# A two-part hybrid encoder layer on eight cores: a new order of the steps, and the residual added by the DMA engines

## The chip, the cores and the metric

The kernel runs on all 8 cores of one Trainium2 chip. Each core runs the same program on its own share of the batch. The metric is device time in microseconds (us) of the slowest core; lower is better.

## What is computed

One layer of a streaming encoder for a prompt (4 sequences of 8192 rows of 1024) and a sample of 32 short streams (32 rows each). Cut to what matters:

```python
h = rms_norm(x, g_pre) * (1 + scale) + shift
z, xbc, dt_raw, u, v, gt = split(h @ w_in)                 # 5648 columns
xbc = silu(causal_conv(xbc))                               # width 4; then x (16 heads x 64), B, C
dt = softplus(dt_raw + dt_bias)                            # exp, then ln
y = ssd_scan(x, dt, a, B, C, state)                        # chunked scan: exp of sums of dt * a
ssd_out  = (y + d_skip * x) * silu(z)
gmlp_out = silu(gt) * u * (W_s @ layer_norm(v) + b_s)
mix = concat(ssd_out, gmlp_out) @ w_out
out = x + gate * rms_norm(mix, g_post)                     # x is the residual
```

The outputs are `out` for prompt and sample, the last convolution rows, the scan's states, and the normalised v rows of the sample.

## The kernel before

Each core takes half a sequence (its own rows, `xc`, 4096 rows = n = 16 tiles of 256) and one sample tile of 128 rows. A core also runs the first half of its sequence (`xp`, "F" tiles) for the scan's state alone. The program has two parts.

Part 1 is a loop `for k in range(n + LAG)` (LAG is 2) over `part1(k)`. A step k convolves and scans tile k of F and, two tiles behind, does the gMLP branch for tile m = k - 2 of M (the core's own rows). Part 2 is a loop over i = 1..16 of `part2(i)`: convolution of M tile i, the scan of M tile i - 1, and the output projection of the tile before. It has two halves, `half(0, ...)` and `half(1, ...)`, one per 128 rows. `last_of_part1()` is the passage between the parts, written out by hand; `tail()` is the end.

The order is a list. `make_plan` writes steps such as `("xb", g, t)`; each engine's program (`pe_prog` and so on) walks the whole list and runs what is its own. So an engine runs its instructions strictly in the list's order, and engines meet only at semaphores. What matters of a step is thus its place among the steps of the same engine. The names that the change touches:

- `xb` (TensorE, L959): 16 matmuls of one pair of convolution channels into `psX`. `xa` (ScalarE, L1259): two evictions of it into `acc`. `tp` (VectorE, L1488): six taps of 0.4 us each that add to `acc` from `psX`; the next `xb` waits for them. `sl` (ScalarE, L1281): SiLU of `acc`. There are 5 or 6 such pairs t for a tile.
- `g`, `u`, `z` (TensorE, L923): 16 matmuls each into one of two banks `psG`, which all of `g`, `u`, `z`, `tr`, `tf`, `tx`, `tb`, `cb`, `dt`, `cu`, `sg` take in turn, so each waits for the eviction of the one two before it. `ge`, `ze` (ScalarE, L1335, L1346): SiLU out of `psG`. `ue` (VectorE, L1533): product with u. `v` (TensorE, L982), `vs` (VectorE, L1543), `vn` (ScalarE, L1357, and GpSimd): layer norm. `mx`, `me`: spatial mixing through `psQ` and its product.
- `dt` (TensorE, L996), `dq` (VectorE, L1581, L1585), `dp` (ScalarE, L1287 Exp and L1289 Ln, then VectorE, L1598, L1601), `cu` (TensorE, L1008 to L1020), `ce` (ScalarE, L1301, L1304, Exp): the step sizes dt and the decays.
- `tr` and `ev`: transposes of the next tile's rows and their eviction. `hu` of part 1 (VectorE, L1510) and of part 2 (VectorE, L1515, ScalarE, L1379 into `Hbf`): the state.
- Part 2: `m2` (GpSimd, L849), `sg` (TensorE, L1120, fills both `psG` banks), `ew` (ScalarE, L1388, two Exps into `EW`), `em` (GpSimd, L860, a mask product on `EW`), `ym` (TensorE, L1130 to L1139), `ye` (VectorE, L1688), `zs` (L1667), `o` (TensorE, L1155, the output projection in four quarters into `psO`), `oe` (its end), `shd` (GpSimd, L866, decay of the four sample states), `hc` (GpSimd, L780, a small copy).
- `oe` before: ScalarE squares `psO` into `tmpo` (L1396), VectorE L1696, GpSimd's power (L875), VectorE writes `tmpo` = `psO` * rstd * gate (L1700), GpSimd adds `tmpo` to `res` (L878) and issues the store of `res` (L880). `res` was loaded with the rows of x by a DMA that SyncE issued at `("o", ..., 0)` (L702).

ScalarE needs a table load (ACT_TABLE_LOAD, put in by the compiler ahead of the activation) when its function is not in the table that it holds. In the trace such a load stands ahead of Exp after SiLU, and ahead of SiLU after Exp; Identity, Copy and Square never have one.

On ScalarE, step k of part 1 runs before the change: xa0, ge0, bt, sq, sl0, xa1, vn0, **ge1, dp, xa2, ce, ev, sl1**, sq, sl2, xa3, ge2, ev, vn1, xa4, sl3, ge3, sl4. A half of part 2 runs: bt, xa, sl, xa, **ew0, ew1, hu, oe, sl, xa, ze, ze, sl**.

## Time and profile before

| | |
|---|---|
| time, median of 3 runs | 1582.01 us (1580.62 to 1751.29) |
| the profiled execution | 1582.45 us |
| its span, slowest core (core 1) | 1580.8 us (cores 1569.7 to 1580.8) |
| TensorE busy | 1426.9 us, 90% |
| VectorE busy | 1017.2 us, 64% |
| ScalarE busy | 861.0 us, 54% |
| GpSimd busy | 630.9 us, 40% |
| granted TensorE clock, mean | 0.954 |
| DMA | 144.82 MB, mean 92 GB/s |

The span is the time from the first to the last instruction of the slowest core. Part 1 fills it to about 740 us, the passage between the parts to about 865 us, part 2 to about 1475 us, and the rest is the sample tile and the tail. "Busy" of an engine is the time in which it ran an instruction; idle time of an engine that is not the last to be waited for costs nothing.

### The profile page before, as it was taken

Reading aid. Unit: us, or ns where it says so; the run is one execution under the profiler, and the core shown is the slowest. Engines: PE = TensorE matmul, PEld = TensorE weight load, DVE = VectorE, ACT = ScalarE, POOL = GpSimd, SP = SyncE. Lnnn points to the kernel's source line nnn. Section 1 sums busy time; section 2 is a strip of 40 time slices with the busy share of each in tenths; the row PEclk is TensorE's granted clock in tenths of the full one; section 3 lists DMA queues with packets and bytes.
Section 4 is the critical chain, followed back from the end, with each engine's and each line's share of the span. In section 5 each row is a group of like instructions: output and inputs, shape, how many; then the busy total and the mean of one; then the engine's idle time right before and its main releaser. Section 6 shows DMA issues by size and latency. Waiting matters only on the chain.

```text
span 1580.8 us, 34423 instructions; the slowest of 8 cores (1569.7 to 1580.8 us)
## 1 busy us (share of the span) xinstructions
PE 1426.9 (90%) x11958; PEld 1006.6 (64%) x11958; DVE 1017.2 (64%) x2076; ACT 861.0 (54%) x1489; POOL 630.9 (40%) x478
## 2 busy tenths in 40 slices
...
GB/s 248 195 183 170 67 62 80 101 103 107 108 108 93 71 80 81 81 54 68 67 68 141 68 81 81 67 69 81 81 80 54 69 81 81 81 81 74 28 63 107
DMA packets 75735, 144.82 MB, mean 92 GB/s; under 512 B 9613, under 2 KB 46487, under 8 KB 75567
## 3 DMA queue, kind: packets, MB, share of 16 engines
...
q14 instruction: 67, 0.55, 0.1%
...
## 4 chain that ended last, share of the span: by engine, by line
PE 62%; DVE 14%; issue 8%; ACT 7%; POOL 5%; DMA 3%; SPq 0%; DVEq 0%; ACTq 0%; POOLq 0%
PE psX L959 15%; PE psO L1155 15%; PE psG L923 12%; DVE acc L1488 6%; PE psO L982 5%; POOL EW L860 3%; DVE tmpo L1700 3%; ACT EW L1388 2%; DMA wx<-w_in 2%; PE psG L1028 2%; PE psG L1120 2%; ACT L1287 1%; POOL small L875 1%; ACT acc L1259 1%; DVE xs L1419 1%
## 5 line engine op out<-in xcount | busy, mean ns | idle before, releaser
L1488 DVE SCALAR_TENSOR_TENSOR acc<-psX,smallc,acc 128x256 f32<-128x256 f32 (+1 forms) x1092 | 443.4, 472 | 79.9 <-ACT acc L1259 79.9
L959 PE MATMUL psX<-hT,wx 128*128 128x259 bf16 (+1 forms) x2912 | 371.3, 283 | 54.6 <-DVE acc L1488 47.7
L959 PEld LDWEIGHTS psX<-hT,wx 128*128 128x128 bf16 x2912 | 285.1, 101 | 128.6 <-issue 66.8
L1259 ACT ACTIVATE acc<-psX,smallc 128x256 f32<-128x256 f32 (+1 forms) x364 | 198.6, 558 | 221.5 <-PE psX L959 219.9
L860 POOL TENSOR_TENSOR EW<-EW,mCBT 128x1024 bf16<-128x1024 bf16 x66 | 139.6, 2126 | 205.4 <-ACT EW L1388 205.4
L755 POOL TENSOR_TENSOR small<-small,smallc 128x2 f32<-128x2 f32 (+1 forms) x33 | 23.0, 697 | 346.4 <-DVE small L1429 346.4
L923 PE MATMUL psG<-hM,wu 128*128 128x256 bf16 (+1 forms) x1088 | 126.7, 270 | 11.2 <-ACT sgt L1335 6.4
L923 PE MATMUL psG<-hM,wg 128*128 128x256 bf16 (+1 forms) x1088 | 127.2, 271 | 9.7 <-DVE bufC L1533 7.7
L1155 PE MATMUL psO<-wout,gC 128*128 128x512 bf16 x528 | 130.5, 392 | 4.2 <-DVE tmpo L1700 4.2
L923 PE MATMUL psG<-hT,wz 128*128 128x256 bf16 (+1 forms) x1088 | 128.3, 272 | 1.4 <-ACT bufB L1346 1.1
L1281 ACT ACTIVATE bufA<-acc 128x512 bf16<-128x512 f32 (+1 forms) x132 | 81.9, 621 | 84.0 <-DVE acc L1488 83.5
L831 POOL TENSOR_TENSOR vhat<-vhat,gvBb 128x1024 bf16<-128x1024 bf16 x33 | 70.6, 2140 | 140.5 <-ACT vhat L1357 140.5
L1155 PE MATMUL psO<-wout,bufB 128*128 128x512 bf16 x528 | 126.5, 384 | 0.0
L849 POOL TENSOR_TENSOR M<-DA,cmB 128x1024 bf16<-128x1024 f32 x66 | 124.0, 1903 | 0.7
L923 PEld LDWEIGHTS psG<-hM,wu 128*128 128x128 bf16 x1088 | 101.4, 98 | 31.5 <-issue 16.2
L982 PE MATMUL psO<-wv,hM 128*128 128x512 bf16 x528 | 119.3, 379 | 0.0
L923 PEld LDWEIGHTS psG<-hM,wg 128*128 128x128 bf16 x1088 | 102.6, 98 | 21.5 <-issue 10.3
L923 PEld LDWEIGHTS psG<-hT,wz 128*128 128x128 bf16 x1088 | 101.8, 98 | 18.0 <-issue 3.3
L878 POOL TENSOR_TENSOR res<-res,tmpo 128x1024 f32<-128x1024 f32 x33 | 77.6, 2353 | 50.6 <-DVE tmpo L1700 50.6
L1155 PEld LDWEIGHTS psO<-wout,gC 128*128 128x128 bf16 x528 | 51.5, 101 | 56.5 <-issue 11.3
L1155 PEld LDWEIGHTS psO<-wout,bufB 128*128 128x128 bf16 x528 | 50.9, 99 | 56.8 <-issue 3.2
L982 PEld LDWEIGHTS psO<-wv,hM 128*128 128x128 bf16 x528 | 50.4, 98 | 54.6
...
## 6 DMA issues: line engine op xcount, KB each, us to landing
xin<-xp SPq DMA_DIRECT2D x32, 512.0 KB, 4.4
xin<-xc SPq DMA_DIRECT2D x32, 512.0 KB, 4.3
res<-xc SPq DMA_DIRECT2D x32, 512.0 KB, 4.5
yc<-res POOLq DMA_DIRECT2D x32, 512.0 KB, 3.9
...
ht_scr<-hM SPq DMA_DIRECT2D x16, 512.0 KB, 2.8
gc_scr<-bufC SPq DMA_DIRECT2D x16, 512.0 KB, 2.7
hT<-ht_scr SPq DMA_DIRECT2D x16, 512.0 KB, 4.0
```

What stands on the lines that cost most here:

```text
L831: e.tensor_tensor(out=vhat[j][:], in0=vhat[j][:], in1=gvB[:], op=ALU.mult).then_inc(vg_full, 1)
L849: e.tensor_tensor(out=M2[:, hh * 8:(hh + 1) * 8, :], in0=DA[:, 16 * ch + 8 * hh:16 * ch + 8 * hh + 8][:, :, None].to_broadcast([128, 8, 128]),
L860: e.tensor_tensor(out=EW[:, hh * 8:(hh + 1) * 8, :], in0=EW[:, hh * 8:(hh + 1) * 8, :], in1=mCBT[:, hh:hh + 1, :].to_broadcast([128, 8, 12 ...
L878: e.tensor_tensor(out=res[m % 2][:], in0=res[m % 2][:], in1=tmpo[:], op=ALU.add).then_inc(res_sum, 1)
L923: r = e.matmul(psG[slot][:, c * TS:(c + 1) * TS], lhsT=w_[:, kc, (2 * t + c) * 128:(2 * t + c + 1) * 128], rhs=h[:, kc, c0:c0 + TS], start ...
L959: r = e.matmul(dst, lhsT=wx[:, kc, (2 * t + c) * 128:(2 * t + c + 1) * 128], rhs=hT[g % 2][:, kc, 4:132] if g == 2 * n else hT[g % 2][:, k ...
L982: r = e.matmul(psO[:, cbk * 512:(cbk + 1) * 512], lhsT=hM[s % 2][:, kc, j * 128:(j + 1) * 128], rhs=wv[:, kc, cbk * 512:(cbk + 1) * 512], ...
L1155: r = e.matmul(psO[:, cbk * 512:(cbk + 1) * 512], lhsT=src[:, kc % 8, j * 128:(j + 1) * 128], rhs=wout[:, kc, cbk * 512:(cbk + 1) * 512], ...
L1259: e.activation(out=dst, in_=src, func=AF.Identity, scale=cw[:, i, 3:4], bias=cb[:, i:i + 1]).then_inc(acc_full, 1)
L1281: e.activation(out=dst, in_=acc[m % 2][:, :, 0:W], func=AF.Silu).then_inc(conv_out, 1)
L1488: op = e.scalar_tensor_tensor(out=dst, in0=src, scalar=cw[:, i, k:k + 1], in1=dst, op0=ALU.mult, op1=ALU.add)
L1700: e.scalar_tensor_tensor(out=tmpo[:], in0=psO[:], scalar=small[:, 26:27], in1=GG[v][:], op0=ALU.mult, op1=ALU.mult).then_inc(o_free, 1)
```

## The change

Two things. The order in the list is new in all its passages. And the residual: SyncE's DMA at `("o", ..., 0)` copies the rows of x from the input straight to the output, both in DRAM; VectorE writes `psO` * rstd * gate into `res`, with a wait for the store of two tiles before; GpSimd's addition is gone, and its store accumulates onto the rows in DRAM. ScalarE's square in `oe` waits for the square before it in place of the addition. Cut where steps move without meaning for an engine's own order:

```diff
         mn = m_ok(m + 1)
         mp1 = 0 <= m - 1 < n
+        add(ct(0), "xa", g, ct(0, 1))
+        add(ml, "ge", m, 0)
         add(scan, "tf", fp, 0)
         add(ct(0), "xb", g, ct(0, 1))
+        add(mp1, "mx", m - 1, 1)
+        add(scan, "xd", fp, 0)
         add(scan, "hd", fp)
...
         add(ml, "v", m, 0)
         add(ct(0), "sl", g, ct(0, 1))
+        add(ct(1), "xa", g, ct(1, 1))
         add(ml, "u", m, 0)
         add(ml, "vs", m, 0)
         add(ml, "ue", m, 0)
-        add(ct(1), "xa", g, ct(1, 1))
+        add(conv or ml, "dt", k)
+        add(conv or ml, "dq", k)
         add(scan, "ms", fp)
         add(ml, "vn", m, 0)
         add(ct(1), "xb", g, ct(1, 1))
-        add(scan, "hu", fp)
         add(f_ok(fn), "xs", "F", fn)
-        add(conv or ml, "dt", k)
-        add(conv or ml, "dq", k)
         add(ml, "g", m, 1)
-        add(ml, "ge", m, 1)
         add(ct(1), "tp", g, ct(1, 1))
         add(conv or ml, "dp", k)
-        add(k == GATE_AT(n), "gt", 0)
+        add(ml, "ge", m, 1)
         add(ct(2), "xb", g, ct(2, 1))
+        add(scan, "hu", fp)
         add(conv or ml, "cu", k)
         add(ct(2), "xa", g, ct(2, 1))
+        add(ct(1), "sl", g, ct(1, 1))
         add(conv or ml, "ce", k)
-        add(f_ok(fn), "tr", "F", fn, 0)
-        add(ml, "u", m, 1)
+        add(k == GATE_AT(n), "gt", 0)
         add(ml, "ue", m, 1)
         add(f_ok(fn), "ev", "F", fn, 0)
         add(ct(2), "tp", g, ct(2, 1))
-        add(ct(1), "sl", g, ct(1, 1))
+        add(f_ok(fn), "tr", "F", fn, 0)
         add(k < 2, "ws", k, 0)
+        add(ml, "u", m, 1)
         add(f_ok(fn), "tr", "F", fn, 1)
...
+        add(ct(4), "tp", g, ct(4, 1))
         add(ml, "ge", m, 3)
-        add(ct(4), "tp", g, ct(4, 1))
         add(ml, "g", m, 3)
+        add(ct(4), "sl", g, ct(4, 1))
+        add(ml, "mx", m, 0)
         add(mn, "tr", "M", m + 1, 1)
+        add(ml, "u", m, 3)
         add(mn, "ev", "M", m + 1, 1)
         add(ml, "ue", m, 3)
         add(ml, "me", m, 0)
-        add(ml, "u", m, 3)
-        add(ct(4), "sl", g, ct(4, 1))
-        add(ml, "mx", m, 0)
...
@@ last_of_part1 @@
-            ("g", s, 0), ("ge", s, 0), ("xb", n + 1, 0), ("xa", n + 1, 0), ("vn", s, 0), ("u", s, 0), ("ue", s, 0),
-            ("z", 0, 0), ("ze", 0, 0), ("tp", n + 1, 0), ("g", s, 1), ("ge", s, 1), ("sl", n + 1, 0),
...
+            ("me", m, 1), ("cu", k + 1), ("xb", n + 1, 0), ("xa", n + 1, 0), ("ce", k + 1), ("g", s, 0),
+            ("ge", s, 0), ("z", 0, 0), ("u", s, 0), ("ze", 0, 0), ("tp", n + 1, 0), ("ue", s, 0),
+            ("xb", n + 1, 1), ("g", s, 1), ("vn", s, 0), ("ue", s, 1), ("sl", n + 1, 0), ("xa", n + 1, 1),
+            ("u", s, 1), ("z", 0, 1), ("ge", s, 1), ("tp", n + 1, 1), ("ue", s, 2), ("sl", n + 1, 1),
...
@@ half, in part2 @@
             add(s_, "mz", a, j)
+            add(i == n and j == 0, "shd")
+            add(s_, "ew", a, j, 0)
+            add(s_, "em", a, j, 0)
             add(s_, "sg", a, j, 0)
-            add(s_, "ew", a, j, 0)
-            add(i == n and j == 0, "shd")
-            add(s_, "zs", a, j)
+            conv(p + 1, "sl")
             add(o_, "o", c, t, 3)
-            add(s_, "ms", a, j)
-            add(s_, "sg", a, j, 1)
             add(s_, "ew", a, j, 1)
             add(s_, "em", a, j, 1)
+            add(s_, "zs", a, j)
+            add(s_, "ms", a, j)
+            add(j == 1 and i < n, "hc", n + i + 1)
+            add(s_, "sg", a, j, 1)
             add(s_, "hu", a, j)
             add(o_, "oe", c, t)
+            conv(p + 2, "xb", "xa")
...
             add(s_ and a < n, "m2", *nxt)
-            conv(p + 1, "sl")
-            add(i == 1 and j == 0, "gg")
             conv(p + 2, "tp")
             add(s_, "ye", a, j, 0)
...
             add(zv and zs_[0] is not None, "z", i, zs_[0])
             add(zv and zs_[0] is not None, "ze", i, zs_[0])
+            add(s_, "ym", a, j, 0)
             add(zv and j == 0, "gl", i)
-            add(s_, "ym", a, j, 0)
+
+            add(s_, "ym", a, j, 1)
+            conv(p + 2, "sl")
+            add(s_, "ye", a, j, 1)
             for z_ in zs_[1:]:
                 add(zv and z_ is not None, "z", i, z_)
                 add(zv and z_ is not None, "ze", i, z_)
-
-            add(s_, "ye", a, j, 1)
-            add(s_, "ym", a, j, 1)
-            conv(p + 2, "sl")
...
@@ sp_prog @@
-                    src, row = (xsm, 0) if s == n else (xc, s * 256 + j * 128)
+
+                    src, dst, row = (xsm, ysm, 0) if s == n else (xc, yc, s * 256 + j * 128)
                     if m > 2:
                         e.wait_ge(d_y[m % 2], 16 * ((m - 1) // 2))
-                    e.dma_start(out=res[m % 2][:], in_=src[row:row + 128, :]).then_inc(d_res[m % 2], 16)
+                    e.dma_start(out=dst[row:row + 128, :], in_=src[row:row + 128, :]).then_inc(d_res[m % 2], 16)
...
@@ pool_prog @@
-                    e.tensor_tensor(out=res[m % 2][:], in0=res[m % 2][:], in1=tmpo[:], op=ALU.add).then_inc(res_sum, 1)
-                    e.wait_ge(res_sum, m)
-                    e.dma_start(out=dst[row:row + 128, :], in_=res[m % 2][:]).then_inc(d_y[m % 2], 16)
+                    e.dma_start(out=dst[row:row + 128, :], in_=res[m % 2][:], accum_op=ALU.add).then_inc(d_y[m % 2], 16)
...
@@ act_prog @@
                     if m > 1:
-                        e.wait_ge(res_sum, m - 1)
+                        e.wait_ge(ssq2, m - 1)
...
@@ dve_prog @@
                     e.wait_ge(rstd2, m)
-                    e.scalar_tensor_tensor(out=tmpo[:], in0=psO[:], scalar=small[:, 26:27], in1=GG[v][:],
+                    if m > 2:
+                        e.wait_ge(d_y[m % 2], 16 * ((m - 1) // 2))
+                    e.scalar_tensor_tensor(out=res[m % 2][:], in0=psO[:], scalar=small[:, 26:27], in1=GG[v][:],
                                            op0=ALU.mult, op1=ALU.mult).then_inc(o_free, 1)
```

On ScalarE, step k of part 1 then runs: xa0, ge0, bt, sq, sl0, xa1, vn0, **dp, ge1, xa2, sl1, ce, ev**, sq, sl2, xa3, ge2, ev, vn1, xa4, sl3, ge3, sl4. A half of part 2 runs: bt, xa, sl, xa, **ew0, sl, ew1, hu, oe, xa, ze, sl, ze**. TensorE's order changes in part 1 from "ms, xb1, dt, g1" to "dt, ms, xb1, g1" and from "g3, tr, u3, mx0" to "g3, mx0, tr, u3"; in part 2 from "z, ym0, z, ym1" to "z, ym0, ym1, z". VectorE's order in part 1 changes from "hu, xs, dq, tp1, dp, ce" to "dq, xs, tp1, dp, hu, ce"; in part 2 it stays: tp, lx, mc, tp, zs, hu, oe, tp, ye, ye.

## Rows read from the trace of the kernel before

**Rows 1.** Busy time per stretch, core 1: stretch, length, PE, PEld, DVE, ACT, POOL, clock, DMA.

```profile
360.00:400.00 40.00, 37.59 (x347) 28.84 (x345) 30.53 (x69) 24.44 (x44) 10.78 (x11) 1.00 0.36 103
...
720.00:760.00 40.00, 33.40 (x281) 24.64 (x279) 25.66 (x57) 17.23 (x30) 8.01 (x9) 0.96 0.14 45
...
1000.00:1040.00 40.00, 39.31 (x330) 26.79 (x328) 28.54 (x53) 25.13 (x40) 25.96 (x17) 1.00 0.23 80
```

**Rows 2.** Chain that ended last, one half of part 2: start us, length us, what.

```profile
1096.94 1.96 PE psX L959 x16
...
1111.82 1.47 POOL EW L860
...
1113.91 0.57 POOL small L875
...
1114.57 1.28 DVE tmpo L1700
1115.85 1.97 DVE acc L1488 x5
...
1117.96 1.96 PE psX L959 x16
```

**Rows 3.** Timeline of ScalarE (ACT) in the same half: start us, length us.

```profile
1107.15 1.28 ACT L1388 ACT_TABLE_LOAD   x1 [1.90 <-PE psG L1120]
1108.45 1.08 ACT L1388 ACTIVATE EW<-psG 128x512 bf16<-128x512 f32 x2
1109.76 1.09 ACT L1388 ACTIVATE EW<-psG 128x512 bf16<-128x512 f32 x2 [0.23 <-PE psG L1120]
...
1112.79 0.19 ACT L1396 ACTIVATION_READ_ACCUMULATOR tmpo<-psO 128x1 f32 x1
1113.00 1.28 ACT L1281 ACT_TABLE_LOAD   x1
1114.29 0.63 ACT L1281 ACTIVATE bufA<-acc 128x512 bf16<-128x512 f32 x1
```

**Rows 4.** One line each: ScalarE's table loads ahead of Exp in both parts.

```profile
L1287 ACT ACT_TABLE_LOAD  x19: 1283/1283/1283, 71.7 to 798.1; - x19
...
L1388 ACT ACT_TABLE_LOAD  x32: 1283/1283/1283, 845.3 to 1530.3; - x32
```

**Rows 5.** Timeline of TensorE (PE), end of one step k and middle of the next.

```profile
640.54 1.91 PE L923 MATMUL psG<-hM,wu 128*128 128x256 bf16 x16 [0.39 <-ACT sgt L1335]
...
660.43 1.95 PE L959 MATMUL psX<-hT,wx 128*128 128x259 bf16 x16 [1.15 <-DVE acc L1488]
662.69 0.41 PE L1008 MATMUL psG<-dtw,cmF 128*128 128x64 f32 x2 [0.31 <-DVE dtw L1601]
...
664.67 0.60 PE L923 MATMUL psG<-hM,wu 128*128 128x256 bf16 x4 [0.26 <-ACT EX L1304]
```

**Rows 6.** Timeline of ScalarE in the same step k.

```profile
657.29 1.20 ACT L1357 ACTIVATE vhat<-psO,small 128x1024 bf16<-128x1024 f32 x1
659.38 0.60 ACT L1335 ACTIVATE sgt<-psG 128x512 bf16<-128x512 f32 x1 [0.89 <-PE psG L923]
659.99 1.28 ACT L1287 ACT_TABLE_LOAD   x1
...
664.16 0.22 ACT L1301 ACTIVATE exF<-psG 128x64 f32<-128x64 f32 x1 [1.11 <-PE psG L1020]
```

**Rows 7.** Timeline of TensorE in the passage between the parts.

```profile
817.39 1.86 PE L923 MATMUL psG<-hM,wg 128*128 128x128 bf16 x16 [6.90 <-DVE bufC L1533]
```

**Rows 8.** Timeline of GpSimd (POOL): the decay of the sample states.

```profile
1509.02 7.47 POOL L866 TENSOR_TENSOR SH<-SH,totS 128x1024 f32<-128x1024 f32 x4
```

**Rows 9.** Chain that ended last, in the tail.

```profile
1539.12 2.37 POOL res L878
```

**Rows 10.** DMA issues (KB each, median us to landing): the stores of the output.

```profile
yc<-res POOLq DMA_DIRECT2D x32, 512.0 KB, 3.9
```

**Rows 11.** Timeline of SyncE's (SP) issues in the same half as rows 2.

```profile
1109.57 0.38 SPq L702 DMA_DIRECT2D res<-xc  x1
```

More of the change, by code:

```diff
@@ L79, in part1 @@
         mp1 = 0 <= m - 1 < n
+        add(ct(0), "xa", g, ct(0, 1))
+        add(ml, "ge", m, 0)
         add(scan, "tf", fp, 0)
         add(ct(0), "xb", g, ct(0, 1))
+        add(mp1, "mx", m - 1, 1)
+        add(scan, "xd", fp, 0)
         add(scan, "hd", fp)
-        add(scan, "xd", fp, 0)
-        add(ct(0), "xa", g, ct(0, 1))
-        add(mp1, "mx", m - 1, 1)
-        add(ml, "ge", m, 0)
         add(scan, "xd", fp, 1)
-        add(ct(0), "tp", g, ct(0, 1))
-        add(mp1, "me", m - 1, 1)
         add(scan, "tf", fp, 1)
@@ L93, in part1 @@
         add(scan, "tb", fp)
+        add(ct(0), "tp", g, ct(0, 1))
+        add(mp1, "me", m - 1, 1)
         add(scan, "bt", fp)
@@ L130, in part1 @@
         add(full, "v", m, 1)
+        add(ct(3), "xb", g, ct(3, 1))
         add(ct(2), "sl", g, ct(2, 1))
         add(ct(3), "xa", g, ct(3, 1))
-        add(ct(3), "xb", g, ct(3, 1))
         add(ml, "g", m, 2)
@@ L139, in part1 @@
         add(ml, "ge", m, 2)
-        add(ct(3), "tp", g, ct(3, 1))
-        add(ml, "ue", m, 2)
         add(mn, "ev", "M", m + 1, 0)
@@ L144, in part1 @@
         add(k < 2, "ws", k, 2)
+        add(ct(3), "tp", g, ct(3, 1))
+        add(ml, "ue", m, 2)
         add(ct(4), "xb", g, ct(4, 1))
```

34 lines of the change are left out of this document (15 added, 19 removed).

## Prediction

> **What bounds the kernel now.** I read the busy times by stretch first. In the steady stretch of part 1 TensorE is busy 37.6 of 40 us, in that of part 2 39.3 of 40, with the granted clock at 1.00, the upper of its two levels [rows 1]. So little can be won in either loop, and any delay that reaches TensorE is lost whole. ScalarE is busy 24.4 to 25.1 of 40: it has room on average, but not necessarily at the place where its result is awaited.
>
> Then the chain that ended last. In a half of part 2 it doesn't run over TensorE alone: from `ew1` it goes to GpSimd's mask product `em1`, GpSimd's power, VectorE's end of the output projection (L1700), five convolution taps, and the next `xb` [rows 2]. This loop closes 21.02 us after the `xb` before it (1096.94 to 1117.96). TensorE waits only a few tenths there, so two loops of nearly one length lie side by side: TensorE's own work, and this chain through ScalarE, GpSimd and VectorE. In part 1 the waits are small ones on TensorE: 1.15 us for taps, 0.31 for `dp`, 0.26 for `ce`, 0.39 for `ge3` [rows 5].
>
> Last, the table loads. Each costs 1283 ns, without spread: 19 ahead of `dp`, 32 ahead of `ew` [rows 4], and as many for the way back to SiLU. A load is issued after the wait of its own activation, not during it: ahead of `ew0` ScalarE idles 1.90 us for `sg` and only then loads [rows 3]. So a load adds to the way of the step in front of which it stands.
>
> **The change in part 2.** Before, `ew0, ew1, hu, oe` run on the Exp table and `sl, xa, ze, ze, sl` on the SiLU table: two loads per half. The new order has `sl` between `ew0` and `ew1`: ew0, load, sl, load, ew1, then hu, oe, xa, load, ze. That is four. Step by step in the clock of rows 2 and 3: `ew0` ends at 1109.53; SiLU's load and `sl` (1.28 + 0.63, its taps are done) bring 1111.47; Exp's load 1112.77; `ew1` starts there instead of 1109.76, 3.0 us later, and ends 1113.86 [rows 3]. Behind it in ScalarE's queue stand the copy of the state, 0.15 us closer since its input now lies ready, and the square. The square's result was out at 1112.98 (1112.79 + 0.19) and is now out at 1115.83; VectorE's L1696 takes 0.11 later, GpSimd's power starts at about 1116.25 (0.3 us after L1696 starts, my estimate for the hand-over). GpSimd's `em1` doesn't decide any more: it starts at 1113.9, takes 2.1 and ends at 1116.0. The power started at 1113.91 [rows 2]: 2.34 us later. From there nothing changes: L1700, then the taps of the third pair, then the next `xb`, all in VectorE's unchanged order. The half goes from 21.02 to 23.36 us. That the table was left on Exp costs no second time: `ze` now carries the load that `sl` carried, and it has room.
>
> TensorE's new order "ym0, ym1, z" doesn't cover this. It waits 1.6 us ahead of the first `z`, for the bank that `ew1` has to empty, and the rest of its slack at the next `xb`. 21.02 us of its work and small waits fit within 23.36. GpSimd loses the addition, 2.35 us per half, but that stands behind L1700, not ahead of the chain; nothing waits for it in the steady halves, so it is worth nothing there. Halves with both a convolution and a scan: 28 of i = 2..15 and the second of i = 1, 29 in all. 29 x 2.34 = **+68 us**. Bounds: if the 0.3 us hand-over is 0.8 (the old distance from L1696 to the power, when GpSimd was still busy) 29 x 2.8 = +81; if ScalarE's delay of 3.0 passed whole, +87; if only `em1` counted (1116.0 against 1113.91), +61.
>
> **The change in part 1.** Behind the end of a step: `mx0` moved between `g3` and `tr` covers the wait for `ge3`, 0.39 us idle, 0.56 with its hand-over [rows 5]: TensorE gains 0.57. `dt` ahead of `ms` and `xb1`, and `dq` ahead of `xs`, free VectorE: the taps of pair 1 no longer wait for `hu`, but for `xb1` itself. With TensorE 0.57 early, `u0` ends at 653.33, `dt` 654.1, `ms` 655.0 and `xb1` starts there; its second half is out 1.8 later, eviction 0.8 with the hand-over, four further taps 1.8: `xb2` at 659.4 against 660.43 [rows 5]. So far -1.03. Now ScalarE [rows 6]: `vn0` from 657.55 to 658.65; `dp` follows at once (load 1.28, Exp and Ln 0.5, done 660.46), `cu` at 661.35 against 662.69. But `ge1` must load SiLU: 660.46 + 1.28 + 0.6 = 662.3; xa2 1.0; sl1 0.55: 663.85; `ce` must load Exp again: 665.13, its first Exp there instead of 664.16. `u1` waits for the bank that `ce` empties and started 0.51 after `ce`: 665.66 against 664.67 [rows 5]. TensorE has been free since 663: the gain is eaten, and **0.99 us per k** is lost. What follows on VectorE hangs on `u1` and moves along. 15 steps (k = 2..16): **+15 us**. Bounds: if TensorE's early gains don't arrive, +2.6 per k, +39; if `ce` were not late, -1.3 per k, -20. I take the middle, since each station of it has a row. For k = 0 and 1, without `g` and `u`, `ce` and the taps behind it come 1.5 us later: **+3**, with 0 and +5 as ends.
>
> **Passage, tail, residual.** In the passage TensorE waits 6.90 us for VectorE's `ue` of the sample tile [rows 7], which stood behind `vn` of that tile, and that behind two DMA loads. The new list has `tp` and `ue` ahead of this `vn`: TensorE can do one `xb`, `g`, `u`, `z` in that time, 5.3 us, and `dp` ahead of `ge1` gains another 0.8 there: **-6** (from 0 to -8). In the tail the decay of the four sample states, 7.47 us on GpSimd [rows 8], stood between `em0` and `em1`; it now stands ahead of both, in a time in which GpSimd idles: **-6** (0 to -8). The addition is on the chain once, 2.37 us [rows 9]: **-2.4**. The square's new wait is for its own earlier square, which is long done.
>
> For the DMAs the trace has neither a copy within DRAM nor an accumulating store. A plain store lands in 3.9 us [rows 10]. Lower end: the same. Upper end: three times as much, since bytes are read twice and written once: 12 us. Who would wait: VectorE's L1700 now asks for the store of two tiles before, and behind it stand the third taps, `ye` and so the next `xb`; that store was issued some 40 us earlier. SyncE asks for the same store ahead of its copy, as before; the copy issued at 1109.57 [rows 11] belongs to the next half, and its store was issued 11.7 us earlier (one half before the 1109.57's own at about 1119). GpSimd asks for the copy ahead of its store, 20 us after the copy's issue; behind it stand `m2` and the state's decay, for which the dropped addition leaves 2.35 us more room. So up to 12 us for a landing costs nothing, and so does an issue on GpSimd that takes 2 us longer. I take 0, with -1 to +5 as ends.
>
> Sum: 68 + 15 + 3 - 6 - 6 - 2.4 = +71.6. The profiled execution took 1582.45 us beside its span of 1580.8, 0.4 above the median of 1582.01. 1582.45 + 71.6 = 1654.0 us; I predict **1654**.
>
> A page's price for the same thing, in sentences of their own. The Trainium skill, "ScalarE: Activation LUTs", section "What ACT_TABLE_LOAD costs", gives 1283 ns for the load, which is this trace's number, and on top about 1380 ns of drain for every switch. By it two extra switches per half and three on the way of part 1 would cost 29 x 2.76 + 15 x 4.1, 142 us more, about 1796. The rows speak against it: from the accumulator read (1112.79 + 0.19) to the load 0.02 us, from the load's end to `sl` 0.01 [rows 3].
>
> **Rivals.** (1) The loads hide: ScalarE idles over a third of the time, and if the loads ran within its waits, only the gains would be left: 15 x -1.3, -6, -6, -2.4, and up to 0.3 us per half, -43: 1539, faster than before. It decides as soon as a load may start ahead of its operand's wait. Against it: the 1.90 us of idle time ahead of the load [rows 3]. 0.05. (2) The clock falls: TensorE would be 87% busy in part 2. At 94% the clock was 1.00, in the slice at 83% 0.96 [rows 1]. If 0.9 were granted, the 10 us of a half from `xb` to `sg`, which stay on the chain, would cost 1.1 more, 29 x 1.1 = +32: 1686. 0.11. (3) The chain gives half back, because the part that I have as fixed has room that the rows don't show: 1.0 to 1.2 us per half and nothing in part 1: 1600 to 1620. 0.09. (4) The accumulate lands later than 20 us, and SyncE and VectorE queue behind it: each us beyond that costs one per half, at 25 us 29 x 5 = +145: 1800. Nothing but its newness speaks for it. 0.03. (5) The page's drain, 1796: 0.01. (6) The table loads are placed otherwise than by function, so that the order alone does nothing but small things: 1575: 0.02.
>
> **Chances.** The forecast has 0.69, its own range 1632 to 1678. The rest as above. 2% of 1582 is 31.6 us, about what a measurement of this kernel can tell from no change. Faster by more than that: 0.05 (rival 1). Within: 0.07 (rival 6, and the lower half of rival 3). Slower: 0.88. The range leaves out rival 1, 4, 5, 6 and the lower part of 3, and takes in the clock: 1622 to 1690.
>
> **What would show it.** In the new profile: 58 more table loads in part 2 and some 36 in part 1, about 120 us more busy time of ScalarE; `ew1` 3.0 us behind the end of `ew0`; TensorE's waits for `ew` ahead of `z` of 1.6 us and for taps at the `xb` of each half; halves of 23.4 us; in part 1 a wait of `u1` for `ce` of 2.7 us and steps of 41.8 us in place of 40.8; GpSimd's L878 gone, 78 us less busy. I am wrong if the halves stay at 21 us or if the loads' number hasn't grown. If halves are 23.4 and the time isn't near 1654, it is the passage, the tail or part 1.

## The result, and the profile after

The changed kernel takes 1685.89 us (median of 4 runs, 1679.65 to 1695.35), the kernel before, beside it, 1583.21: a ratio of 1.0659, 95% interval 1.0579 to 1.0739. The prediction was 1654, its range 1622 to 1690. The direction and its main cause were right. The forecast lies 32 us low, and most of that is one term, part 1. The profiled execution took 1679.65 us; its span is 1678.1, of core 3.

The page's first part says how much more ScalarE has to do, and how much less GpSimd:

```profile
PE 1444.5 (86%) x11958; PEld 1009.3 (60%) x11958; DVE 1020.6 (61%) x2076; ACT 971.7 (58%) x1583; POOL 563.8 (34%) x445
```

ScalarE was busy 861.0 us with 1489 instructions before; it now has 94 more, all of them table loads. They stand in the groups by line (ScalarE alone: line, operation, count, busy us, mean ns, idle ahead of it):

```profile
L1387 ACT ACT_TABLE_LOAD x61 | 78.3, 1283 | 66.3 <-PE psG L1119 65.8
L1280 ACT ACT_TABLE_LOAD x49 | 62.9, 1283 | 8.1 <-DVE acc L1487 7.1
L1345 ACT ACT_TABLE_LOAD x31 | 39.8, 1283 | 3.0 <-PE psG L922 2.5
...
L1334 ACT ACT_TABLE_LOAD x18 | 23.1, 1283 | 2.7 <-PE psG L922 2.1
L1300 ACT ACT_TABLE_LOAD x16 | 20.5, 1283 | 0.3
```

`ew` (L1387) has 61 in place of 32 [rows 4]; `ze` (L1345), `ge` (L1334) and `ce` (L1300) had 2, 2 and none. The last four of the 94 stand ahead of `sl` (L1280, 49 in place of 47) and of the second line of `ce` (L1303, 2 in place of none).

Where they lie in a half of part 2 is seen in ScalarE's timeline; it answers to [rows 3]:

```profile
961.40 1.28 ACT L1387 ACT_TABLE_LOAD   x1 [1.90 <-PE psG L1119]
962.69 1.09 ACT L1387 ACTIVATE EW<-psG 128x512 bf16<-128x512 f32 x2
963.79 1.28 ACT L1280 ACT_TABLE_LOAD   x1
965.09 0.63 ACT L1280 ACTIVATE BC<-acc 128x512 bf16<-128x512 f32 x1
965.74 1.28 ACT L1387 ACT_TABLE_LOAD   x1
967.03 1.08 ACT L1387 ACTIVATE EW<-psG 128x512 bf16<-128x512 f32 x2
...
971.00 1.28 ACT L1345 ACT_TABLE_LOAD   x1
```

From `ew0` to `ew1` it is 4.34 us where it was 1.31. The chain that ended last carries this on to the next `xb`, as in [rows 2]; below it, GpSimd's and VectorE's timelines of the same half:

```profile
951.18 1.96 PE psX L958 x16
972.56 1.97 DVE acc L1487 x5
974.67 1.96 PE psX L958 x16
...
998.08 1.95 PE psX L958 x16
```

```profile
968.32 2.13 POOL L861 TENSOR_TENSOR EW<-EW,mCBT 128x1024 bf16<-128x1024 bf16 x1 [2.22 <-ACT EW L1387]
970.55 0.56 POOL L876 TENSOR_TENSOR small<-small,smallc 128x1 f32<-128x1 f32 x1
```

```profile
970.17 0.15 DVE L1695 TENSOR_SCALAR small<-small 128x1 f32<-128x1 f32 x1 [5.15 <-ACT tmpo L1395]
971.28 1.28 DVE L1701 SCALAR_TENSOR_TENSOR res<-psO,small,GG 128x1024 f32<-128x1024 f32 x1 [0.96 <-POOL small L876]
```

Halves take 23.49 and 23.41 us (951.18, 974.67, 998.08). Before, they took 21.02 and 21.15 in turn. Over 26 halves the mean is 23.45 us (927.84 to 1537.65) in place of 21.09 (886.06 to 1434.33). One thing differs from the forecast: `em1` ends at 970.45, later than VectorE's small step (970.32), and GpSimd goes on to the power without a wait. So it is `em1`, which was forecast to decide no more, that still decides, and not the square. The two were forecast 0.25 us apart, and the size is nearly the same: the power starts 19.37 us after the half's `xb` in place of 16.97, 2.40 later.

In part 1 the place to look at is TensorE's `u1`; TensorE's timeline at that line in four successive steps:

```profile
312.26 1.91 PE L922 MATMUL psG<-hM,wu 128*128 128x256 bf16 x16 [2.28 <-ACT EX L1303]
354.77 3.54 PE L922 MATMUL psG<-hM,wu 128*128 128x256 bf16 x16 [2.50 <-ACT EX L1303]
398.90 3.40 PE L922 MATMUL psG<-hM,wu 128*128 128x256 bf16 x16 [2.50 <-ACT EX L1303]
443.12 3.26 PE L922 MATMUL psG<-hM,wu 128*128 128x256 bf16 x16 [2.50 <-ACT EX L1303]
```

The wait was 0.26 us [rows 5] and was forecast at about 2.7. What was not forecast is the second column: the same 16 matmuls take 3.3 to 3.5 us in these steps instead of 1.91 (elsewhere in part 1 mostly between 2.4 and 3.6). A step after a slow `u1` is 44.1 us long (354.77 to 398.90), after the fast one 42.5 (312.26 to 354.77). The stretches tell why (columns as in [rows 1]):

```profile
380.00:420.00 40.00, 36.12 (x319) 27.26 (x317) 27.92 (x67) 26.00 (x44) 10.76 (x11) 0.96 0.29 91
1000.00:1040.00 40.00, 35.73 (x273) 23.10 (x271) 24.78 (x44) 26.09 (x38) 17.89 (x12) 1.00 0.28 74
```

In part 1 the granted clock was at its lower level for a part of the time. In part 2 it was not, though TensorE is busy no more there and waits 1.68 us ahead of the first `z` of a half:

```profile
967.77 1.91 PE L922 MATMUL psG<-hT,wz 128*128 128x256 bf16 x16 [1.68 <-ACT EW L1387]
```

Two loads on SyncE's queue mark the stages in every trace, the first and last `hT<-ht_scr` and the first `gC<-gc_scr`; here the kernel before and, in the second fence, the changed one:

```profile
L687 SPq DMA_DIRECT2D hT<-ht_scr x17: 524/524/612, 723.4 to 1432.9; - x17
L695 SPq DMA_DIRECT2D gC<-gc_scr x17: 326/327/5921, 842.9 to 1505.0; - x17
```

```profile
L687 SPq DMA_DIRECT2D hT<-ht_scr x17: 539/579/638, 765.8 to 1536.8; - x17
L695 SPq DMA_DIRECT2D gC<-gc_scr x17: 325/326/6984, 883.0 to 1613.0; - x17
```

The cores of one execution differ by some us, so the table has medians over the eight cores. "Part 1" ends with the first load of hT, "passage" with the first of gC, "part 2" with the last of hT, and "tail" holds the last halves and the end. In some executions (two of the changed kernel's four, and those of e6) a pair of cores was at a lower granted clock than the others and some 10 to 15 us longer, which the times of the slowest core include and the medians hardly do; in the two marked * it was cores 0 to 3, wholly or in part, and the row is of cores 4 to 7.

| kernel | part 1 | passage | part 2 | tail | span |
|---|---|---|---|---|---|
| before | 723.5 | 119.1 | 589.9 | 142.2 | 1575.3 |
| changed | 762.2 | 118.5 | 654.3 | 140.0 | 1676.2 |
| e1 residual alone | 721.7 | 119.5 | 591.9 | 142.4 | 1574.8 |
| e2 sl of part 2 back | 761.0 | 117.5 | 593.4 | 132.6 | 1604.8 |
| e3 loads of part 1 back* | 724.2 | 116.1 | 654.5 | 139.8 | 1634.2 |
| e4 both back | 723.6 | 115.9 | 592.8 | 134.9 | 1567.3 |
| e5 gap filled | 749.4 | 118.5 | 653.8 | 140.1 | 1661.8 |
| e6 Identity | 763.2 | 117.4 | 592.8 | 132.2 | 1608.2 |
| e7 passage alone | 722.0 | 117.8 | 590.0 | 142.8 | 1573.2 |
| e8 passage, shd past ew 0 | 722.1 | 118.1 | 590.1 | 142.7 | 1573.3 |
| e9 passage, shd ahead of em 0 | 721.1 | 117.8 | 589.6 | 135.7 | 1565.3 |
| e10 sl 1 back | 749.8 | 118.3 | 654.3 | 139.7 | 1662.7 |
| e11 ge 1 back | 763.8 | 118.5 | 653.6 | 140.1 | 1676.7 |
| e12 three moves alone* | 744.6 | 120.1 | 649.7 | 148.4 | 1663.1 |

Between the first two rows lie 100.9 us: +38.7, -0.6, +64.4 and -2.2 by stage (medians, so the parts make 100.3).

### The profile page after: what moved, and what is told of

Its sections match the earlier page's. It is cut to its first block, busy times and chain, and to the rows that moved or that the text cites. A ratio compares the mean times of both kernels' runs of the same rounds, so it can differ in the third digit from the quotient of the medians.

```text
span 1678.1 us, 34482 instructions; the slowest of 8 cores (1672.0 to 1678.1 us)
## 1 busy us (share of the span) xinstructions
PE 1444.5 (86%) x11958; PEld 1009.3 (60%) x11958; DVE 1020.6 (61%) x2076; ACT 971.7 (58%) x1583; POOL 563.8 (34%) x445
## 4 chain that ended last, share of the span: by engine, by line
PE 62%; DVE 12%; ACT 10%; issue 8%; POOL 4%; DMA 3%; SPq 0%; ACTq 0%; DVEq 0%; POOLq 0%
PE psX L958 16%; PE psO L1154 14%; PE psG L922 12%; DVE acc L1487 7%; PE psO L981 6%; DVE res L1701 2%; ACT L1387 2%; PE psG L1119 2%; POOL EW L861 2%; DMA wx<-w_in 2%; PE psG L935 2%; PE psG L1027 2%; ACT EW L1387 1%; ACT L1300 1%; POOL small L876 1%
## 5 line engine op out<-in xcount | busy, mean ns | idle before, releaser
L1258 ACT ACTIVATE acc<-psX,smallc 128x256 f32<-128x256 f32 (+1 forms) x364 | 195.1, 565 | 208.2 <-PE psX L958 208.2
L861 POOL TENSOR_TENSOR EW<-EW,mCBT 128x1024 bf16<-128x1024 bf16 x66 | 140.1, 2125 | 327.1 <-ACT EW L1387 327.1
L922 PE MATMUL psG<-hM,wu 128*128 128x256 bf16 (+1 forms) x1088 | 139.3, 286 | 33.0 <-ACT EX L1303 29.8
L922 PEld LDWEIGHTS psG<-hT,wz 128*128 128x128 bf16 x1088 | 99.6, 98 | 73.8 <-issue 59.8
L1280 ACT ACTIVATE bufA<-acc 128x512 bf16<-128x512 f32 (+1 forms) x132 | 82.3, 623 | 101.9 <-DVE acc L1487 101.5
L922 PEld LDWEIGHTS psG<-hM,wu 128*128 128x128 bf16 x1088 | 106.6, 103 | 56.4 <-issue 36.7
L850 POOL TENSOR_TENSOR M<-DA,cmB 128x1024 bf16<-128x1024 f32 x66 | 132.6, 2164 | 0.0
L981 PE MATMUL psO<-wv,hM 128*128 128x512 bf16 x528 | 124.1, 389 | 0.0
L1695 DVE TENSOR_SCALAR small<-small 128x1 f32<-128x1 f32 x33 | 5.1, 153 | 162.9 <-ACT tmpo L1395 162.9
L1208 ACT ACTIVATE xs<-xin 128x1024 bf16<-128x1024 f32 x65 | 68.3, 1055 | 29.0 <-PE psG L935 27.0
```

The source lines that it names most:

```text
L850: e.tensor_tensor(out=M2[:, hh * 8:(hh + 1) * 8, :], in0=DA[:, 16 * ch + 8 * hh:16 * ch + 8 * hh + 8][:, :, None].to_broadcast([128, 8, 128]),
L861: e.tensor_tensor(out=EW[:, hh * 8:(hh + 1) * 8, :], in0=EW[:, hh * 8:(hh + 1) * 8, :], in1=mCBT[:, hh:hh + 1, :].to_broadcast([128, 8, 12 ...
L922: r = e.matmul(psG[slot][:, c * TS:(c + 1) * TS], lhsT=w_[:, kc, (2 * t + c) * 128:(2 * t + c + 1) * 128], rhs=h[:, kc, c0:c0 + TS], start ...
L981: r = e.matmul(psO[:, cbk * 512:(cbk + 1) * 512], lhsT=hM[s % 2][:, kc, j * 128:(j + 1) * 128], rhs=wv[:, kc, cbk * 512:(cbk + 1) * 512], ...
L1208: e.activation(out=xs[j][:], in_=xin[j][:], func=AF.Square, accum_out=small[:, j:j + 1]).then_inc(ssq, 1)
L1258: e.activation(out=dst, in_=src, func=AF.Identity, scale=cw[:, i, 3:4], bias=cb[:, i:i + 1]).then_inc(acc_full, 1)
```

## The experiments

**The parts taken back.** e1 is the kernel before with the change's residual: copy in DRAM, L1701 writing `res`, accumulating store.

```diff
-e.dma_start(out=res[m % 2][:], in_=src[row:row + 128, :])
+e.dma_start(out=dst[row:row + 128, :], in_=src[row:row + 128, :])
-e.tensor_tensor(out=res[m % 2][:], in0=res[m % 2][:], in1=tmpo[:], op=ALU.add)
-e.dma_start(out=dst[row:row + 128, :], in_=res[m % 2][:])
+e.dma_start(out=dst[row:row + 128, :], in_=res[m % 2][:], accum_op=ALU.add)
```

> The old order, with the new residual alone (copy within DRAM, accumulating store, no addition on GpSimd). My theory is that nothing of the loss comes from it: in the steady halves of part 2 nothing waits for GpSimd's addition, and the tail has it once on the chain. Expected 1577 to 1582 us, halves of 21.0 us as before (883.96 to 1474.26 for 28 of them), GpSimd 78 us less busy. The rival is that copy, accumulating store (landing in 5.5 us in place of 3.9, issue 0.89 us in place of 0.62) and the slower GpSimd operations beside them carry a share of the +66 us of part 2: then the halves are longer than 21.3 us and the time is above 1592.

Measured: 1582.68 us, ratio to before 1.003 (1.0005 to 1.0055). The residual by itself is worth nothing, or costs a little. In the table part 2 has 2.0 us more and the tail is the same. The mean half is 21.17 us (887.26 to 1437.61) in place of 21.09.

e2, e3 and e4 are the changed kernel with one or both groups of moves undone.

```diff
 # e2 and e4, part 2
-            conv(p + 1, "sl")
             add(o_, "o", c, t, 3)
...
             add(o_, "oe", c, t)
+            conv(p + 1, "sl")
 # e3 and e4, part 1: ge 1 ahead of dp, sl 1 behind ce and the evacuation
+        add(ml, "ge", m, 1)
         add(conv or ml, "dp", k)
-        add(ml, "ge", m, 1)
...
-        add(ct(1), "sl", g, ct(1, 1))
         add(conv or ml, "ce", k)
...
         add(f_ok(fn), "ev", "F", fn, 0)
+        add(ct(1), "sl", g, ct(1, 1))
```

> The changed kernel, with one step of part 2 moved back: SiLU of the second channel pair stands behind oe again, not between ew0 and ew1, so each half has two table loads in place of four. All else of the new order stays (ym0, ym1, z; the residual in the DMA engines). My theory: the halves go from 23.4 back to 21.0 us, 29 x 2.37 = 69 us less than the changed kernel, 1611 to 1617. The rival, that TensorE's new order around z and ym or the residual's DMAs make the halves long, expects the halves to stay above 22.5 us and less than 25 us to be won.

> The changed kernel, with two steps of part 1 moved back: ge1 ahead of dp, and sl1 behind ce and ev, so step k has two table loads in place of four. dt, dq, ms and mx0 stay where the change put them. My theory: u1 no longer waits 2.5 us for ce, the matmuls behind it run at the upper clock again, and the step goes from 43.6 us to 40.2 (0.6 below before, for mx0 and dt): 14 x 3.2 and some 3 for k = 0 and 1, 45 to 50 us less than the changed kernel, 1630 to 1640. The rival, that the earlier dt and mx0 themselves cost in part 1, expects steps that stay above 41.5 us.

> The changed kernel with both moves of the two kernels before: two table loads per step k and per half. If the two parts add up, it wins 69 and 45 to 50 us on the changed kernel: 1560 to 1570, which is 12 to 22 us below the kernel before, for the passage, the tail and part 1's earlier mx0 and dt. If the parts share one limit (for instance the clock), less than their sum: above 1580.

e2: 1613.52 us, ratio 1.0209 (1.0176 to 1.0243), as expected. Its chain:

```profile
925.37 1.96 PE psX L958 x16
...
946.40 1.96 PE psX L958 x16
...
967.64 1.96 PE psX L958 x16
```

The halves shown are 21.03 and 21.24; the mean is 21.17 (925.37 to 1475.83), that of e1. So of the 2.36 us that a half grew, the new residual has 0.08 and the two loads 2.28. e3: ratio 1.0398 (1.0365 to 1.0431), the lowest run 1641.5, just above the expected 1630 to 1640; part 1 is back at 724.2. e4: 1574.4 us, ratio 0.9971 (0.9957 to 0.9986), where 1560 to 1570 was expected. Undoing three placements takes back the whole loss, but the 1.3 us a step that the rest of the order was to win in part 1 (0.6 by the expectation of e3) don't come. TensorE's waits in a step of e4 show where they went:

```profile
626.00 1.96 PE L958 MATMUL psX<-hT,wx 128*128 128x259 bf16 x16 [0.76 <-DVE acc L1487]
628.66 0.41 PE L1007 MATMUL psG<-dtw,cmF 128*128 128x64 f32 x2 [0.70 <-DVE dtw L1600]
630.63 1.91 PE L922 MATMUL psG<-hM,wu 128*128 128x256 bf16 x16 [0.26 <-ACT EX L1303]
```

Against [rows 5] the wait at `xb2` is 0.39 shorter and the one at `cu`, for `dp`, 0.39 longer: what one end gains the other waits. The wait of 0.39 ahead of `u3` is gone, yet a step is hardly shorter: the mean period of `u1` is 40.88 us (344.19 to 671.21, eight steps) in place of 40.97 (336.90 to 664.67).

**Load or place?** e6 keeps the order of the changed kernel and takes the table load from the activation in the middle. It leaves out the SiLU of two channel pairs, so its output is not that of the layer.

```diff
-e.activation(out=dst, in_=acc[m % 2][:, :, 0:W], func=AF.Silu)
+e.activation(out=dst, in_=acc[m % 2][:, :, 0:W],
+             func=AF.Identity if n < g < 2 * n and t in (1, 4) and (g, t) != (n + 1, 1) else AF.Silu)
```

> The changed kernel, where the activation of the conv pairs 1 and 4 of each slice in part 2 (the one that the change puts between ew0 and ew1) is Identity in place of SiLU: it leaves out the SiLU of these pairs, and so needs no table load of its own; order and operations are otherwise those of the changed kernel. Theory A (the two extra table loads are the price, not the place of the activation): one table load goes from ahead of it and one from behind it, ew1 comes 2.57 us sooner, and only the activation itself, 0.65 us, is left on the way: halves of 21.0 to 21.7 us in place of 23.36, 48 to 68 us faster than the changed kernel, 1618 to 1638 us. Theory B (the activation's place, its wait for the taps or what it hands to GpSimd, is what costs): halves stay above 22.5 us, the time above 1660.

Measured: 1624.98 us, ratio 1.0248 (1.0174 to 1.0322); part 2 at 592.8, where e2 has 593.4. The mean half is 21.17 us (925.26 to 1496.84), that of e2. ScalarE's timeline of a half:

```profile
950.80 1.28 ACT L1388 ACT_TABLE_LOAD   x1 [1.90 <-PE psG L1119]
952.09 1.09 ACT L1388 ACTIVATE EW<-psG 128x512 bf16<-128x512 f32 x2
953.06 0.63 ACT L1280 ACTIVATE bufA<-acc 128x512 bf16<-128x512 f32 x1
953.58 1.09 ACT L1388 ACTIVATE EW<-psG 128x512 bf16<-128x512 f32 x2
```

The activation still stands between `ew0` and `ew1`, and costs nothing that can be measured. So the price of part 2 is the two loads, not the place. The Trainium skill, "ScalarE: Activation LUTs", section "Table sets: the hidden batching unit", says that cheap functions such as identity are in every table set; this trace agrees, there is no load around it.

**Wait or clock?** e5 gives TensorE work while it waits for `ce`: the transposes ahead of `u1`, six times over.

```diff
-                    for j in range(chunks(S, s)):
+                    for j in (0, 1) * 6 if (S, h) == ("F", 0) and s > 1 else range(chunks(S, s)):
```

> The changed kernel, with TensorE given work for its wait ahead of u1 in part 1: the transposes of the next slice's first half (8 of 128 columns, 0.44 us) are issued six times over, with the same output, from the third slice on. Nothing else moves and every table load stays. Theory A (of the 2.65 us a step lost in part 1, about 1 is the wait and the rest is that u1 runs at the lower clock after an idle stretch of 2.5 us, 3.0 to 3.6 us in place of 1.91): u1 takes 1.91 to 1.95 in all steps, steps that took 44.1 take 42.3 to 42.8, and the kernel is 14 to 24 us faster than the changed one, 1661 to 1671 us, though TensorE has 2.2 us more to do in each step. Theory B (the late exponential alone sets the step, and u1's longer time is only where it is seen): steps stay at 44 us, the time at 1680 to 1692. Theory C (the extra transposes delay u1 and what follows): slower than the changed kernel by up to 10 us.

Measured: 1668.33 us, ratio 1.0528 (1.0451 to 1.0605). `u1` takes 1.91 us in every step read, two of them here from TensorE's timeline. Below them stands the stretch from 400 to 560 us, which had 147.22 us of PE and a clock of 0.96 in the changed kernel:

```profile
393.36 1.91 PE L922 MATMUL psG<-hM,wu 128*128 128x256 bf16 x16 [0.27 <-ACT EX L1303]
436.10 1.91 PE L922 MATMUL psG<-hM,wu 128*128 128x256 bf16 x16 [0.27 <-ACT EX L1303]
```

```profile
400.00:560.00 160.00, 151.81 (x1473) 119.60 (x1490) 117.66 (x262) 99.56 (x169) 42.49 (x43) 1.00 0.37 100
```

`ce` comes as late as before, TensorE has 2.2 us more to do a step, and the kernel is faster: by 14.4 us in the table (1661.8 against 1676.2), by 17.6 in the median of the runs. The step shown is 42.7 us, and the mean of eight is 42.5 (350.76 to 690.96) in place of 43.8 (354.77 to 705.42). Part 1 is 12.8 us shorter. That is what keeping the clock up gave back. The Trainium skill, "TensorE: Matmul & The Clock Gate", section "What's actually happening", gives 1.2 GHz for an idle and 2.4 GHz for a busy engine; the rows agree in that 3.5 us for `u1` is near twice 1.91.

e10 and e11 undo one of part 1's two moves each (the third hunk above, and the second). Either leaves a SiLU between the two exponentials, and so it should leave all the loads.

> The changed kernel with one of the two moves of part 1 undone: sl of pair 1 back behind ce and the evacuation that follows it, ge 1 stays between dp and ce. The number of table loads stays as it is (ge 1 still takes SiLU's table between the two exponentials), only the activation itself, 0.64 us, leaves the stretch ahead of ce. Theory (a wait of 2.5 us is answered by a lower clock, a shorter one is not): u1's wait falls from 2.50 to some 1.86 us and u1 takes 1.91 in all steps: 13 steps save 0.64 and up to 1.4 more, part 1 ends 12 to 20 us sooner than in the changed kernel, 1664 to 1674 us. Rival (the loss is in proportion to the wait): 0.64 us a step, 8 us, 1676 to 1679. Second rival (the wait for the table alone, without a threshold): nothing, 1683 to 1688.

> The changed kernel with the other of the two moves of part 1 undone: ge 1 back ahead of dp, sl of pair 1 stays between dp and ce. Again SiLU's table is still needed between the exponentials, by sl 1, and the number of loads stays; only ge 1's 0.60 us leaves the stretch from dp to ce, though dp itself then waits for ge 1. Theory (two loads come back only where both moves are undone; one alone gives its activation's time and what the clock gives back): as with sl 1, 8 to 18 us less than the changed kernel, 1667 to 1677 us. Rival (each of the moves costs a load of its own): 1.9 us a step, 25 us or more, under 1660.

e10: 1666.79 us, ratio 1.0544 (1.0520 to 1.0568), part 1 at 749.8, inside the theory's range. But not by its mechanism:

```profile
389.88 2.74 PE L922 MATMUL psG<-hM,wu 128*128 128x256 bf16 x16 [1.98 <-ACT EX L1303]
433.45 1.91 PE L922 MATMUL psG<-hM,wu 128*128 128x256 bf16 x16 [1.98 <-ACT EX L1303]
475.60 3.11 PE L922 MATMUL psG<-hM,wu 128*128 128x256 bf16 x16 [1.98 <-ACT EX L1303]
```

With one and the same wait `u1` is fast in some steps and slow in most. The loads are there as expected: ScalarE has 1579 instructions, 4 less than in the changed kernel. e11: 1681.18 us, ratio 1.0635 (1.0611 to 1.0659), outside both theories:

```profile
396.33 3.55 PE L922 MATMUL psG<-hM,wu 128*128 128x256 bf16 x16 [2.15 <-ACT EX L1303]
440.66 3.57 PE L922 MATMUL psG<-hM,wu 128*128 128x256 bf16 x16 [2.15 <-ACT EX L1303]
```

A wait 0.35 us shorter than in the changed kernel, and `u1` is slow in every step shown, the steps 44.3 us long. In the changed kernel itself one `u1` took 1.91 us after a wait of 2.50 (619.45), and in e4 one took 3.43 after a wait of only 0.26 (301.79), with one of 1.06 ahead of `cu` before it. So the length of this one wait does not decide by itself whether the clock falls. That filling it prevents the fall is shown; what decides for waits between 1.7 and 2.5 us stays open. That each move has a load of its own is refuted: e11 has 1583 ScalarE instructions, as many as the changed kernel, so one of the two moves is enough to bring both loads.

**The passage and shd.** e7 is the kernel before with the new `last_of_part1`. e8 has `shd` moved as well.

```diff
 # e8
+            add(i == n and j == 0, "shd")
             add(s_, "ew", a, j, 0)
-            add(i == n and j == 0, "shd")
```

> The kernel before, with the changed kernel's order of the last step of part 1 alone (the function last_of_part1); all loops keep their order, and the residual is added as before. Theory: the 6.1 us that the changed kernel won between v of the last slice and the first read-out of part 2 come back by themselves: 1573 to 1577 us, ratio 0.995 to 0.998 to the kernel before. Rival: the gain there was only slack left by the late hand-over of a part 1 that ran 3 us a step behind (GpSimd and VectorE had caught up): ratio 0.999 to 1.002.

> The kernel of the passage alone, with shd (the decay of the short tail's states, on GpSimd) also ahead of ew 0 in place of behind it, as the changed kernel has it. Theory: shd lies on the chain of the last half, so another 4 to 8 us go from the tail, which is 106.5 us from the last full half's end in the kernel before: 1565 to 1571 us, ratio 0.990 to 0.994 to the kernel before. Rival: the tail of the changed kernel became shorter by other moves (the addition, hc, zs and the sum of the squares), and shd alone gives under 2 us: 1572 to 1577.

e7: 1579.38 us, ratio 0.9975 (0.9951 to 0.9999), where 1573 to 1577 was expected; the passage is 1.3 us shorter, not 6. The timelines of TensorE and, in the second fence, ScalarE in e7 show what takes a part back, ahead of the last `v`:

```profile
785.35 0.38 PE L1008 MATMUL psG<-dtw,cmF 128*128 128x32 f32 x2 [2.31 <-ACT sgt L1335]
786.33 5.30 PE L982 MATMUL psO<-wv,hM 128*128 128x512 bf16 x16
```

```profile
783.21 1.28 ACT L1335 ACT_TABLE_LOAD   x1
```

In the kernel before, this `cu` waited 1.55 us and the `v` behind it took 3.62 (784.85). The new list has `ge 1` behind `dp` in the passage too, so SiLU's table is loaded first, and `cu` waits for the bank that `ge 1` empties. It is part 1's loss once more, wait and slow matmuls, and the changed kernel shows both (2.31, and 5.30 at 828.58). From the `v` ahead of this one to the one behind it, the last before part 2, it is 29.3 us (772.80 to 802.14) in place of 26.8 (772.17 to 798.97): 2.5 us of what is gained behind the last `v` are lost ahead of it. e8: ratio 1.0003 (0.9959 to 1.0046), the tail as it was. GpSimd's timeline shows that the edit did nothing:

```profile
1507.33 2.12 POOL L860 TENSOR_TENSOR EW<-EW,mCBT 128x1024 bf16<-128x1024 bf16 x1 [20.98 <-ACT EW L1388]
1509.41 7.47 POOL L866 TENSOR_TENSOR SH<-SH,totS 128x1024 f32<-128x1024 f32 x4
1516.85 2.11 POOL L860 TENSOR_TENSOR EW<-EW,mCBT 128x1024 bf16<-128x1024 bf16 x1
```

`shd` is GpSimd's, `ew` ScalarE's, so moving one past the other changes neither queue; `em 0`, which stands far ahead in the list, was what it had to pass. e9 does that:

```diff
+            add(i == n and j == 0, "shd")
             add(s_, "em", a, j, 0)
...
-            add(i == n and j == 0, "shd")
```

> The kernel before with the changed order of the last step of part 1, and shd put ahead of em 0 (and so ahead of both em on GpSimd), as it stands in the changed kernel; in the run of the passage and shd it had been moved past ew 0 alone, em 0 still stood ahead of it on GpSimd, and the 7.5 us of shd lay between em 0 and em 1. Theory: shd then runs while GpSimd is idle (it waits 16 to 21 us there for ew 0), em 1 follows em 0 at once, and the tail from the last load of hT, 142.2 us in the kernel before, is 133 to 137: 1564 to 1571 us, ratio 0.989 to 0.995. Rival: the tail's gain in the changed kernel comes from another of its moves: the tail stays at 141 to 143, 1572 to 1580 us.

```profile
1484.48 7.47 POOL L866 TENSOR_TENSOR SH<-SH,totS 128x1024 f32<-128x1024 f32 x4
1506.39 4.21 POOL L860 TENSOR_TENSOR EW<-EW,mCBT 128x1024 bf16<-128x1024 bf16 x2 [14.44 <-ACT EW L1388]
```

1571.70 us in 6 runs, ratio 0.9943 (0.9923 to 0.9962), the tail 135.7 in place of 142.7: 7.0 us, nearly as much as the instructions take, 7.47 [rows 8]. This version is faster than both kernels, than the kernel before by 0.6%: the new last step of part 1 and `shd` early, the rest as before.

**The three moves alone.** e12 puts them into the kernel before.

```diff
+        add(ml, "ge", m, 1)                  # behind dp
+        add(ct(1), "sl", g, ct(1, 1))        # ahead of ce
+            conv(p + 1, "sl")                # between ew 0 and ew 1
```

> The kernel before with three moves alone: in part 1 ge 1 behind dp and sl of pair 1 ahead of ce, in part 2 sl of the half's second pair ahead of o 3 and so between ew 0 and ew 1. All other steps keep their place, the passage, shd and the residual are those of before. Theory (these three activations and the four table loads that they bring per two exponentials make the whole loss; the rest of the new order and the residual are worth a few us): part 1 ends 34 to 42 us later, the 28 halves cost 60 to 66 and the two halves behind the last load of hT 5 to 9: 99 to 117 us together, 1675 to 1695 us, ratio 1.060 to 1.075. Rival (the rest of the new order makes the machine touchier, and the three moves need it, as where GpSimd's and VectorE's steps lie elsewhere): under 1660, one of the stages clearly less than in the changed kernel.

The lowest of its runs is 1668.1 us, and they differ too much for a ratio. By stages on cores 4 to 7: part 1 +21.1, passage +1.0, part 2 +59.8, tail +6.2, together 88 of the changed kernel's 101 us. So the theory of 99 to 117 us missed, and it missed in part 1: part 2 carries nearly its whole loss, part 1 only half of its 38.7. `u1` waits 1.70 us there and is slow in about every second step; a step after a fast `u1` takes 41.7 us (346.12 to 387.85) in place of the changed kernel's 42.5. So the rest of the new order adds a share of its own in part 1. The waits of 1.70 and 2.50 suggest that it brings TensorE to `u1` earlier, where it then stands idle for longer; no run separates this.

## Why the prediction was partly right

**What the range owes to luck.** 1685.89 lies inside 1622 to 1690, but outside 1632 to 1678, the forecast's own range. The upper end was there for a clock that falls in part 2 (rival 2, 1686). That didn't happen; a miss of much the same size in part 1 took its place.

**Part 2, +68: right in cause and size, wrong at one station.** Four loads a half, `ew1` 3.0 us later, the power 2.4 later, halves of 23.45 on average. Between e2 and the changed kernel part 2 and the tail differ by 60.9 and 7.4, together 68.3 us. e6 shows that it is the loads. The station that failed is `em1`, which still sets the power's start; by the forecast the square did.

**Part 1, +15 and +3: the wait right, its price wrong.** Up to the first load of hT this term made 14 x 0.99 + 3 = 17 us; it measures 38.7, near the upper bound of its range, 39. (That bound, 2.6 a step, isn't written out; `ce` 0.99 late and `cu` 1.34 early make 2.3.) The wait of `u1` for `ce` was forecast at 2.7 and is 2.5. Two steps failed. First, the clock: rival 2 had it fall in part 2, where TensorE is less busy on average, and the forecast gave it nothing in part 1, where it did fall. e5 prices it at 12.8 us. Second, the gain of 1.3 a step, which was to be set against the wait, isn't there: e4 has the new order without the loads and a mean period of 40.88 in place of 40.97, because `cu` then waits for `dp`. With the clock up, in e5, the steps are 42.5 in place of the forecast 41.8, and part 1 is 25.9 us longer than before in place of 17. The 8.9 us between are put down to the missing gain by subtraction; they weren't measured by themselves. With the 12.8 they make the 21.7 that are missing.

**Passage, -6: too large.** Between `v` of the last slice and the first read-out the profiled pair did show 6.1 us less, but the whole stage is 0.6 shorter, 1.3 in e7, 3.2 in e4. The step that failed is `dp` ahead of `ge1`, which was to gain 0.8 there: it puts SiLU's load ahead of `ge1`, TensorE waits 2.31 us, the `v` behind the wait is slow, and 2.5 us are lost (e7). What takes the remainder stays open.

**shd, -6: right**, 7.0 by e9. **The addition, -2.4: not found.** In e1 the tail is 142.4 in place of 142.2. The addition stood on the last chain [rows 9]; in e1 the chain runs there over `em` (GpSimd, 1537.21) and is as long. As e1 also has the slower store, the two aren't told apart.

**Residual, 0 with -1 to +5: right in its bounds.** e1 has 2.0 us more in part 2.

**The signs.** ScalarE was to be about 120 us busier and is 110.7; GpSimd was to be 78 us less busy and is 67.1.

**The rivals.** (6), loads placed otherwise, fell with the count of 94 more loads, which is 58 and 36 as forecast. (1), hidden loads, fell with `ew1`, which comes 3.0 us later. (5), the drain: in ScalarE's timeline nothing stands between activation and load, and the loss is 101, not 214. (4): the stores land in 5.5 us. (3): the mean half is 2.36 us longer, where 2.34 was forecast, so none of it was given back. (2) is right that the clock falls, wrong in the place.
